# An unused identity product ahead of the scores of each attention batch

## The diff under test

From the seventh batch on, a product of the 128 x 128 identity with the identity repeated four times (512 columns) is written into the first bank of the batch's pair, behind the wait that frees the pair and ahead of the scores. The scores then start with `start=True` in the same columns and write over it. Nothing reads it.

```diff
             else:
                 e.wait_ge(*at("pt", 3 if n == 5 else n - 1))
+
+            if n >= 6:
+                mm(bank(b).rearrange("p (a b) -> p a b", a=4), identb, identb.unsqueeze(1).to_broadcast([128, 4, 128]), True,
+                   True)
             for c, f, o in parts:
                 q0 = 512 * j + 128 * f
                 w = 512 - 128 * f
```

## The computation

```python
def _attend(q, k, v, cum_q, cum_k, q_pos, k_pos):
    s = jnp.einsum('bqhd,bkhd->bhqk', q, k, preferred_element_type=jnp.float32) * (HEAD_DIM ** -0.5)
    s = s + (cum_q[..., :, None] - cum_k[..., None, :])
    mask = k_pos[None, :] <= q_pos[:, None]
    s = jnp.where(mask, s, NEG_INF)
    p = jax.nn.softmax(s, axis=-1)
    return jnp.einsum('bhqk,bkhd->bqhd', p.astype(v.dtype), v)
```

## The kernel as it stood

| | us |
|---|---|
| median of 3 runs | 1189.05 (1187.48 to 1190.08) |
| the profiled execution | 1187.75 |
| its span, slowest core (core 2) | 1186.2 |
| spans of the 8 cores | 1181.2 to 1186.2 |

### One profiled run, no edit

How to read it: one execution, slowest core, us unless ns; L and a number is a source line. 1 busy time by engine, 2 the same in 40 slices (tenths; PEclk the granted TensorE clock), 3 DMA queues, 4 the chain that set the end, 5 groups by cost and what they waited for, 6 DMA issues and landing times.

```text
span 1186.2 us, 20728 instructions; the slowest of 8 cores (1181.2 to 1186.2 us)
## 1 busy us (share of the span) xinstructions
PE 983.8 (83%) x7279; PEld 499.5 (42%) x7400; DVE 429.5 (36%) x786; ACT 442.0 (37%) x779; POOL 191.3 (16%) x278
## 2 busy tenths in 40 slices
PE   0137879798588687877689888999999999999998
PEld 0113434345344343433345564444444444444453
DVE  2685565654232424344425653112112212111111
ACT  2106666665345667575824553111111111100000
POOL 2304445424422222221100000000000000000000
PEclk9988989898699797988779999999999999999999
DMA  9951221101947574651297120196222110333311
GB/s 285 246 100 54 90 72 72 63 37 74 82 111 137 112 150 100 127 82 28 51 225 303 72 81 1 36 161 115 49 43 42 37 36 1 104 120 124 124 55 62
DMA packets 55253, 114.51 MB, mean 97 GB/s; under 512 B 20976, under 2 KB 29680, under 8 KB 51568
## 3 DMA queue, kind: packets, MB, share of 16 engines
q0 software_dynamic: 8208, 41.55, 20.3%
q1 hardware_dynamic: 46368, 67.43, 18.5%
q10 hardware_dynamic: 576, 4.19, 1.1%
HBM read 118.78 MB, written 26.33 MB: 122 GB/s over the span
## 4 chain that ended last, share of the span: by engine, by line
PE 59%; ACT 15%; DVE 11%; issue 9%; DMA 2%; POOL 1%; SPq 1%; ACTq 1%; DVEq 0%; POOLq 0%
PE ps L1128 58%; DVE arena L793 2%; DVE arena L829 2%; ACT arena L609 2%; DVE arena L917 2%; ACT arena L705 2%; ACT arena L645 1%; ACT arena L591 1%; ACT arena L738 1%; DMA arena<-xt 1%; ACT arena L741 1%; ACT arena L654 1%; SPq L360 1%; ACT arena L629 1%; DMA arena<-arena 1%
## 5 line engine op out<-in xcount | busy, mean ns | idle before, releaser
L1128 PE MATMUL ps<-arena 128*128 128x512 bf16 (+9 forms) x6943 | 963.3, 308 | 181.9 <-ACT arena L705 39.7
L1128 PEld LDWEIGHTS ps<-arena 128*128 128x128 bf16 (+3 forms) x7064 | 479.7, 105 | 658.6 <-issue 309.1
L705 ACT ACTIVATE arena<-ps 128x1024 bf16<-128x1024 f32 (+1 forms) x160 | 140.2, 893 | 95.5 <-PE ps L1128 94.5
L1101 DVE TENSOR_TENSOR arena<-ps,arena 128x512 bf16<-128x512 f32 (+1 forms) x110 | 63.6, 596 | 242.0 <-PE ps L1128 241.8
L766 ACT ACTIVATE arena<-ps 128x512 f32<-128x512 f32 (+1 forms) x110 | 57.4, 522 | 249.0 <-PE ps L1128 248.2
L1120 DVE SCALAR_TENSOR_TENSOR arena<-ps,arena 128x512 f32<-128x512 f32 x32 | 23.9, 750 | 127.7 <-PE ps L1128 117.4
L560 POOL DMA_DIRECT2D arena<-w_gu x11 | 5.8, 531 | 378.5 <-PE ps L1128 378.5
L609 ACT ACTIVATE arena<-arena 128x128 bf16<-128x128 f32 x112 | 46.1, 482 | 51.6 <-DVE arena L793 51.6
L793 DVE TENSOR_TENSOR arena<-arena 128x1024 f32<-128x1024 f32 (+1 forms) x34 | 44.3, 1304 | 46.9 <-ACT arena L602 46.9
L451 POOL TENSOR_TENSOR arena<-arena 128x512 f32<-128x512 f32 (+1 forms) x34 | 35.5, 1043 | 80.7 <-ACT arena L657 80.7
L418 POOL TENSOR_TENSOR arena<-arena 128x512 f32<-128x512 f32 (+1 forms) x17 | 24.2, 1422 | 92.8 <-ACT arena L591 92.8
(11 more groups left out here) (112 smaller groups left out, 498.6 us busy)
## 6 DMA issues: line engine op xcount, KB each, us to landing
arena<-xt SPq DMA_DIRECT2D x32, 512.0 KB, 17.7
arena<-w_gu POOLq DMA_DIRECT2D x11, 1024.0 KB, 8.3
arena<-arena SPq DMA_DIRECT2D x256, 33.8 KB, 3.5
arena<-w_ada POOLq DMA_DIRECT2D x16, 512.0 KB, 7.0
x_scratch<-arena SPq DMA_DIRECT2D x16, 512.0 KB, 4.6
arena<-x_scratch SPq DMA_DIRECT2D x16, 512.0 KB, 7.2
yp<-arena SPq DMA_DIRECT2D x32, 256.0 KB, 2.1
arena<-w_ada ACTq DMA_DIRECT2D x4, 1024.0 KB, 15.7
```

The source lines that it names most:

```text
L705: e.activation(out=PT[n % 3][:, 0:w], in_=bank(pair(n), 1024)[:, 0:w], func=AF.Exp).then_inc(*sig("pt", n))
L1101: e.tensor_tensor(out=hid[:, f, t0:t0 + n], in0=bank(bank_of("up", f, ci))[:, 0:n], in1=sil[k % 2][:, 0:n], op=ALU.mult).then_inc(*sig("hi ...
L1128: return e.matmul(out=out, lhsT=lhsT, rhs=rhs, start=start, stop=stop, skip_group_check=True)
```

## A guess before measuring

TensorE was taken to bound most of the attention stage. Products costing 20.5 us and 6 us, the rest absorbed, less 6 us credited for the clock, gave about +20 us: 1209 us, range 1192 to 1223.

## On the chip

Change in run time: +1.8%.

The kernel became slower: a median of 1210.09 us (1207.06 to 1211.77) against 1188.26 us, a ratio of 1.018 with a 95% interval of 1.0162 to 1.0198. That is +21.8 us; the profiled execution took 1211.77 us and its slowest core 1210.2 us.

The account below looks back on a forecast made before the run.

Parts of the forecast that it names:

- The main cause: Attention stage: the added product stands behind the bank wait, ahead of the scores, and lengthens the path where TensorE is the limit.
- The price of a product: One 512-column product on TensorE: about 0.205 us at full clock (29 matmuls in 5.95 us), 0.41 us at half.
- The cost of the products: 154 added attention products: about 100 cost 20.5 us, about 15 at half clock 6 us, the rest disappear into waits.
- whole: Attention stretches where TensorE is the limit: a product's full time enters the path; about 100 of 154, 20.5 us.
- double price: Stretches limited by TensorE at half clock, as 546 to 552 us: about 15 products at 0.41 us, 6 us.
- The credit for the clock: Where the granted clock fell to 0.50: added columns may hold part of those stretches at full level, 6 us credited.
- The other side: LayerNorm stretches: clock no longer falls, 25 us of TensorE time returned, half the products absorbed, about 1180 us; faster 0.14.

## Afterwards

### Why the prediction was right, and which of its terms were not

The prediction said 1209 us, +20 us, and 1210.09 us was measured. The main cause stands as it was put: the product is ahead of the scores on TensorE's path, and **where TensorE sets the pace the batch is longer by the time that 512 columns take, 0.215 us at the full clock**; 183.2 us of such batches became 203.0 us, while the 98.6 us of the 40 batches around the convolution's LayerNorm and swish, in which ScalarE and, at their start, VectorE set the pace, stayed at 98.7 us. Limiting the product to these 40 batches cost 2.4 us, limiting it to the other 114 cost 15.9 us (both against 1189.52 us, the median beside them), and both together 21.8 us (against 1188.26 us). In the mean of the cores' spans, averaged over the recorded executions of each kernel (13 of the kernel before), these are 1.5, 16.2 and 17.7 us, so they add up. In the 40 batches TensorE's idle time took the products in: it fell from 37.4 to 30.9 us, and ScalarE's stayed at 21.6 us. In the other batches, doubling the products or cutting them to 128 columns changed the cost in proportion to the columns (1.73 and 0.22 us for four batches at the full clock, against 0.86 us), so it is no matter of one more instruction or of a change of weights.

**The price of a product** was taken from a stretch of dense matmuls as 0.205 us, 29 matmuls in 5.95 us; 0.215 us was measured. In that same stretch the matmuls start 0.216 us apart: the 29 include matmuls that reach over the edges of the window. The Trainium skill, in "TensorE: Matmul & The Clock Gate", section "Back-to-back issue gap", gives about 216 ns for an isolated gap of 512 columns at 2.4 GHz and 131 ns as a sustained figure; the trace agrees with the first, by these 0.215 and 0.216 us, and no stretch here shows the second.

**The cost of the products** was put too high. The prediction let 100 products go into the path whole, at the price of the full clock, and 15 at double price, 26.5 us. To compare, the clock's share is taken out: over the cores of the kernel after, the 114 batches took 199.6 to 208.6 us with 31.0 to 49.2 us at half clock, and a line through these points has a slope of 0.50 us per us, which is what halving the speed of the limiting engine gives (0.44 before; 0.33 to 0.67 over the six kernels profiled, so it is a rough figure). At an equal half-clock time, the 114 products cost 19.8 + 0.5 x (40.9 - 39.0) = 20.8 us, 0.18 us for each.

The step that was off is "whole". In 97 of these batches some cores are at the full clock throughout in both kernels; there the batch grew by 0.165 us on average, three quarters of a product: 55 grew by a whole one or more, the others by less. The double price at half clock was right: of the 12 batches that can be compared so, seven grew by 0.43 us and three more by 0.37 to 0.50 us. The missing part went into waits that TensorE had anyway. In the 114 batches its idle time fell from 28.0 to 24.0 us in the mean of the cores: the wait for ScalarE ahead of the value products (128 x 65) from 2.5 to 1.2 us, and the wait for VectorE's evacuation ahead of the convolution's steps (32 columns of the array, 512 columns moving) from 5.2 to 3.1 us. With 114 whole products at 24.5 us, 4.0 us less idle time and about 1 us from the clock, the account gives 19.5 us, and 19.8 us was measured.

Over all batches the same two waits shrank from 36.4 to 30.0 us and from 5.2 to 3.1 us on the slowest cores; most of the first belongs to the LayerNorm stretches. The matmuls by shape, before (core 2, 305 to 602 us):

```profile
L1128 PE MATMUL ps<-arena 128*128 128x65 bf16 x1088 | 66.2, 205 | 37.5 <-ACT arena L705 36.4
L1128 PE MATMUL ps<-arena 128*32 128x512 bf16 x512 | 55.8, 425 | 14.9 <-DMA arena<-arena 9.4 <-DVE arena L972 5.2 <-issue 0.2
```

The same after (core 3, 305 to 626 us):

```profile
L1128 PE MATMUL ps<-arena 128*128 128x65 bf16 x1088 | 65.0, 203 | 30.8 <-ACT arena L705 30.0
L1128 PE MATMUL ps<-arena 128*32 128x512 bf16 x512 | 55.1, 420 | 14.4 <-DMA arena<-arena 11.2 <-DVE arena L972 3.1
```

**The credit for the clock** was wrong by nearly as much the other way. The prediction gave the change 6 us back for stretches that would stay at 2.4 GHz instead of 1.2 GHz. The time at half clock between the first and the last exponential did fall, from 96.5 to 82.3 us in the mean of the cores. But 11.8 of these 14.2 us lie in the LayerNorm stretches, where TensorE waits for ScalarE at either clock; they gave nothing back. In the 114 batches it fell by 1.9 us, worth about 1 us. So two wrong terms, about 5.7 us too much cost and 5 us too much credit, cancelled: 20.5 us was forecast and 19.8 us found in these batches. These terms come from one profiled execution of each kernel and are good to about 2 us. The direction and the main cause were reasoned; that the total came within about 1 us of the measured time is luck. One stretch of ScalarE's pace shows why a higher clock is worth nothing there; ScalarE in core 2 after, with the logarithms and exponentials of the swish around one exponential of the attention:

```profile
452.01 0.81 ACT L738 ACTIVATE arena<-arena 128x512 f32<-128x512 f32 x1 [1.86 <-DVE arena L1059]
452.91 0.72 ACT L741 ACTIVATE arena<-arena 128x512 f32<-128x512 f32 x1
453.73 0.63 ACT L743 ACTIVATE arena<-arena 128x512 f32<-128x512 f32 x1
454.26 1.01 ACT L705 ACTIVATE arena<-ps 128x1024 bf16<-128x1024 f32 x1
455.17 0.80 ACT L738 ACTIVATE arena<-arena 128x512 f32<-128x512 f32 x1
```

But for a wait for VectorE at the start, ScalarE goes from one to the next with hardly any idle time. The exponentials of two such batches are 3.15 us apart in both kernels, whichever the clock.

**The other side**, 1180 us if the clock never fell in the LayerNorm stretches, was a thin chance for a better reason than the one given. It counted about 80 us at half clock for these stretches; the trace has that much between 372 and 640 us (81.8 us on core 2), but only 46 us of it in them. The prediction doubted that the products would hold the clock; they held part of it, and it was worth nothing there. With the product in those stretches alone, 8.9 us less at half clock came with 98.4 us instead of 98.6 us.

**The rest of the measured 21.8 us** is the choice of the slowest core. In the profiled executions the mean of the cores' spans rose by 20.1 us (1183.8 to 1203.9) and the slowest by 24.0 us (1186.2 to 1210.2); over all executions the mean rose by 17.7 us, and the slowest core's lead over it from 2.9 to 4.9 us. In the profiled execution after, the slowest core is the one with the most time at half clock. Why one core has 31.0 us at half clock in the 114 batches and another 49.2 us, with the same program, was not settled.

### What to carry to other kernels

Before work is added to keep TensorE's clock up, the half-clock time is to be sorted by what sets the pace in it: only half-clock time in which TensorE is the limit can be given back, and here, in the batches that got a product, that was at most 40.9 of 87.4 us. The same sorting prices the added work: nearly free where another engine sets the pace (40 products cost 2.4 us), and most of its column time where TensorE does (0.18 of 0.215 us a product). In this kernel the batches that could have used the higher clock were also those that paid. Mark the stretches by an event that every batch has, such as its exponential, and compare the intervals of the same batches in both traces: here most agree to 0.02 us between cores where the clock is full, so a single product of 0.2 us can be seen.

### What was not expected of the hardware

The clock's relief was uneven. With the same program and the same number of products, cores had between 31.0 and 49.2 us at half clock in the 114 batches, and their times there differed by 9 us (199.6 to 208.6); before, the range was 36.6 to 45.4 us and 181.1 to 184.7 us. Why is not settled. And more work on TensorE is no guarantee: with products of 128 columns the half-clock time between the exponentials did not fall, 99.3 us against 96.5 us in the profiled executions, nor did that of the whole span over all executions, 150.6 us against 151.0 us.
